# Moving the odd weight unit's low-half split of the gate/up loops from VectorE to GpSimd

**Trace summary.** How to read it: one execution, slowest core, us unless ns; L and a number is a source line. 1 busy time by engine, 2 the same in 40 slices (tenths; PEclk the granted TensorE clock), 3 DMA queues, 4 the chain that set the end, 5 groups by cost and what they waited for, 6 DMA issues and landing times. The chain is left out here.

```text
span 2695.1 us, 34657 instructions
## 1 busy us (share of the span) xinstructions
PE 2481.1 (92%) x12230; PEld 2089.1 (78%) x12230; DVE 1328.3 (49%) x1931; ACT 903.3 (34%) x1244; POOL 438.6 (16%) x268
## 2 busy tenths in 40 slices
PE   2999998888789999989999999997988979899998
PEld 2888877777678888779997888875777877788886
DVE  6555424566555553243335555324756755433322
ACT  2333223444433332221112333223544553333321
POOL 2000021333100000211110000112544540000011
PEclk9999998999589999999999999998998978899999
DMA  6555432433136554334445555434545441223232
GB/s 221 188 192 189 136 109 93 129 109 112 49 110 191 189 190 138 100 105 140 140 140 173 193 186 172 135 92 144 143 122 131 129 116 32 77 95 101 94 94 85
DMA packets 117535, 356.09 MB, mean 132 GB/s; under 512 B 14672, under 2 KB 23248, under 8 KB 117328
## 3 DMA queue, kind: packets, MB, share of 16 engines
q1 hardware_dynamic: 110544, 329.88, 39.5%
q0 software_dynamic: 6912, 25.17, 2.6%
HBM read 327.73 MB, written 27.26 MB: 132 GB/s over the span
## 5 line engine op out<-in xcount | busy, mean ns | idle before, releaser
L256 PE MATMUL ps<-h_hi,w_hi 128*128 128x512 f32 x2048 | 820.3, 401 | 35.2 <-DVE h_lo L585 25.6
L251 DVE TENSOR_TENSOR w_lo<-w_raw,w_hi 128x1024 fp32r<-128x1024 f32 x337 | 438.8, 1302 | 780.8 <-ACT w_hi L247 780.7
L257 PE MATMUL ps<-h_lo,w_hi 128*128 128x512 f32 x2048 | 810.2, 396 | 0.0
L258 PE MATMUL ps<-h_hi,w_lo 128*128 128x512 f32 x2048 | 809.3, 395 | 0.0
L247 ACT CAST w_hi<-w_raw 128x1024 fp32r<-128x1024 f32 (+1 forms) x384 | 394.9, 1028 | 869.5 <-PE ps L258 866.9
L256 PEld LDWEIGHTS ps<-h_hi,w_hi 128*128 128x128 f32 x2048 | 393.2, 192 | 127.1 <-issue 41.8
L258 PEld LDWEIGHTS ps<-h_hi,w_lo 128*128 128x128 f32 x2048 | 392.1, 191 | 84.0
L257 PEld LDWEIGHTS ps<-h_lo,w_hi 128*128 128x128 f32 x2048 | 393.2, 192 | 77.7
L251 POOL TENSOR_TENSOR w_lo<-w_raw,w_hi 128x1024 fp32r<-128x1024 f32 (+1 forms) x47 | 94.6, 2013 | 1577.6 <-ACT w_hi L247 1577.6
L256 PE MATMUL ps<-act_hi,w_hi 128*128 128x512 f32 x704 | 276.6, 393 | 6.4 <-POOL w_lo L251 6.3
L258 PE MATMUL ps<-act_hi,w_lo 128*128 128x512 f32 x704 | 274.2, 389 | 0.0
(11 more groups left out here) (84 smaller groups left out, 2707.1 us busy)
## 6 DMA issues: line engine op xcount, KB each, us to landing
w_raw<-gate_up SPq DMA_DIRECT2D x176, 512.0 KB, 3.7
ada_raw<-ada SPq DMA_DIRECT2D x160, 512.0 KB, 4.5
w_raw<-down SPq DMA_DIRECT2D x80, 512.0 KB, 3.6
w_raw<-kv_w SPq DMA_DIRECT2D x48, 512.0 KB, 3.5
w_raw<-mixa_w SPq DMA_DIRECT2D x32, 512.0 KB, 3.8
w_raw<-mixb_w SPq DMA_DIRECT2D x32, 512.0 KB, 3.8
k_raw<-kb SPq DMA_DIRECT2D x64, 192.0 KB, 5.0
q_raw<-qb SPq DMA_DIRECT2D x64, 192.0 KB, 4.0
```

Source lines behind the costliest of these rows:

```text
L251: eng.tensor_tensor(w_lo[:, slot, 0:n], w_raw[:, slot, 0:n], w_hi[:, slot, 0:n].bitcast(F32), ALU.subtract).then_inc(w_lo_done[slot], 2)
L256: nc.tensor.matmul(out_ap, l_hi, r_hi, start=start, stop=False, skip_group_check=skip)
L257: nc.tensor.matmul(out_ap, l_hi, r_lo, start=False, stop=False, skip_group_check=skip)
L258: return nc.tensor.matmul(out_ap, l_lo, r_hi, start=False, stop=stop, skip_group_check=skip)
```

**Old kernel.**

- time, median of 3 runs: 2696.81 us (2692.48 to 2697.39)
- profiled execution: time, span: 2696.81 us, 2695.1 us
- PE busy: 2481.1 us (92%)
- PE weight load busy: 2089.1 us (78%)
- DVE busy: 1328.3 us (49%)
- ACT busy: 903.3 us (34%)
- POOL busy: 438.6 us (16%)
- mean granted TensorE clock: 0.951
- w_lo splits on DVE: 337, 438.8 us busy, mean 1302 ns
- w_lo splits on POOL: 47, 94.6 us busy, mean 2013 ns over two shapes

**Computes.**

```python
D_MODEL, SEQ, DEPTH = 1024, 512, 2
D_FF = 2816

def swiglu(h, w_gate, w_up, w_down):
    return (jax.nn.silu(h @ w_gate) * (h @ w_up)) @ w_down

def reference(...):
    for layer in range(DEPTH):
        ...
        mod = (c_act @ ada_w[layer] + ada_b[layer]).reshape(B, N_SUBLAYERS, 3, D)
        h = modulate(rms_norm(x, norm_g[layer, 0]), mod[:, 0, 0], mod[:, 0, 1])
        x = x + 0.5 * mod[:, 0, 2][:, None, :] * swiglu(h, ffn_w_gate[layer, 0], ffn_w_up[layer, 0], ffn_w_down[layer, 0])
        ... # moba or dilated mixer
        h = modulate(rms_norm(x, norm_g[layer, 2]), mod[:, 2, 0], mod[:, 2, 1])
        x = x + 0.5 * mod[:, 2, 2][:, None, :] * swiglu(h, ffn_w_gate[layer, 1], ffn_w_up[layer, 1], ffn_w_down[layer, 1])
    return rms_norm(x, final_g)
```

**Modification.** In each FFN's gate/up loop the low split of unit `u + 3` is taken out of VectorE's program and put into GpSimd's as a loop of 22 splits ahead of those of the down projection. Semaphores and buffers are the same.

```diff
@@ pool_ffn
             u0 = UNIT0[f"ffn{f}"]
             d0 = u0 + 2 * FT
+            with pool.Fori(0, FT) as i:
+                w_split_lo(pool, i * 2 + u0 + 3, 1)
             n_u = len(DOWN_KS)
@@ dve_ffn
                     nc.vector.tensor_tensor(prod[:, b, :], ps[:, 2 * b + 1, :], silu_g[:, b, :],
                                             ALU.mult).then_inc(pair_free, 1)
-                    w_split_lo(dve, u + 3, 1)
                     dve.wait_ge(act_hi_done, t + FT * f + 1)
                     at = slice(t, t + 1) if isinstance(t, int) else bass.ds(t, 1)
                     nc.vector.tensor_tensor(act_lo[:, at, :], prod[:, b:b + 1, :],
```

**Outcome.** The edit cost 0.74% of the run time.

| | before | after |
|---|---|---|
| time, median of 7 runs | 2692.48 us (2684.49 to 2697.39) | 2710.64 us (2707.55 to 2715.49) |
| ratio | | 1.0074, 95% interval 1.0055 to 1.0092 |
| profiled execution | 2696.81 us, clock 0.951 | 2703.8 us, clock 0.955 |

The change makes the kernel slower by 0.74%, or 20 us (15 to 25), where 47 us were forecast.

A forecast was written before the change was run, and what follows sets the result against it. TensorE was taken to set the pace in the gate/up loops. Stalls of 42 and 7 us plus perhaps 2 us elsewhere gave 2697 + 51 = 2748 us, shaded to 2744 us for first passes waiting anyway; range 2708 to 2772 us.

The forecast's parts named there:

- nothing to gain: Gate/up loops: VectorE's split is hidden under TensorE's 5.43 us weight units, so removing it saves nothing on the path.
- the passes that lose: Gate/up loops: the 40 of 88 passes with a table load stall; the others lose perhaps 2 us in all.
- the split that is not slowed: Table-load passes: GpSimd's 2.37 us split ends at 5.30 us at best, a tie or loss of some 0.2 us.
- the slowing of the split: Table-load passes: VectorE's overlapping operations stretch GpSimd's split to some 3.5 us, ending 6.4 us after release in 30 passes.
- these two terms: Table-load stalls: about 1.4 us in 30 passes, 42 us; in the last FFN about 0.7 us in 10, 7 us.
- the factor 1.6: GpSimd's slowdown beside VectorE additions at kernel start (2.06 instead of 1.26 us), applied to the split after about 0.5 us alone.

**Why the prediction had the direction right and the size wrong.**

**What causes the slowdown.** In 40 of the 88 gate/up passes ScalarE loads a table of 1.28 us before its silu, and so rounds the odd weight unit later. The low-half split of that unit comes next, and TensorE needs it. Counted from the release (the moment at which ScalarE may go on because TensorE has finished a unit), the first weight load of the next unit is due at 4.95 us, ahead of the end of a unit of 5.43 us. VectorE's split of 1.23 us was ready at 4.16 us. GpSimd's takes 2.39 us and is ready at 5.36 us, so the weight load begins 0.47 us late and TensorE stands. Each such pass costs 0.39 us, the four gate/up loops (from the first silu to the last) 15.5 us. With the table loads taken out of the loop, and all 88 splits on GpSimd, the time was that of before (ratio 1.0009); with GpSimd splitting only in every second pass, among them all that have a load, the whole loss of the loops was there (15.5 us; ratio 1.0077).

**Right: nothing to gain.** The forecast said that VectorE's split was hidden, so that removing it would save nothing. With no table load in the loop, so that no pass is late, FFN 0's loop took 233.1 us with the splits on GpSimd and 233.0 us with them on VectorE.

**Right: the passes that lose.** The forecast named the 40 passes with a table load, and let the others lose next to nothing, perhaps 2 us. 40 new waits of weight loads came, and with GpSimd splitting only in the passes without a load the loops kept the 231.6 us of before.

**Right in kind, too small: the split that is not slowed.** The forecast let it end at 5.30 us after the release if nothing slowed it, for a tie or a loss of some 0.2 us. It ended at 5.36 us and cost 0.39 us: the matmul that waited began 0.24 us late, and the next one came 0.34 instead of 0.23 us after it. The forecast's 0.2 us does not fit its own sum either: a stall of 1.4 us for an end at 6.4 us puts the deadline at 5.0 us, and an end at 5.30 us then costs 0.3 us.

**Wrong: the slowing of the split.** This is the step that failed. The forecast let VectorE's act_lo (the low half of the activations) and its adaLN addition stretch the split to some 3.5 us, for a stall of 1.4 us in 30 passes (42 us) and 0.7 us in 10 (7 us). The split kept its 2.39 us, so these two terms came to 11.6 and 3.9 us. The forecast took the factor 1.6 from the kernel's start, where GpSimd's additions took 2.06 instead of 1.26 us and VectorE's 2.10 instead of 1.28, and read it as both engines running slower side by side. The question not asked was which engine begins first. At the start both engines add without a pause and begin in turn (VectorE at 18.33, GpSimd at 19.49, VectorE at 20.53, GpSimd at 21.69 us), so that each addition begins while one of the other engine runs, and all of them are stretched. In the passes with a table load the split begins 0.54 us ahead of act_lo: GpSimd runs at full pace, act_lo is held, 2.40 us instead of 0.69, and the adaLN addition behind it begins only 0.47 us after the split's end. With the adaLN addition placed so that it begins 0.44 us ahead of the split, it was the other way round: the addition 1.28 us as ever, the split 3.08 us, each late pass of FFN 0 to 2 0.7 us dearer, and the time 2731.08 us (ratio 1.015). The stretching of act_lo itself cost nothing: with all 88 at 2.4 us and no table load the ratio was 1.0009.

The Trainium skill, page "SBUF — State Buffer", section "Who interferes with whom", has it as "Issue order, not op shape, decides who blocks"; its section "SBUF: two separate sides" says that an operation of VectorE with two SBUF inputs and a GpSimd operation that reads SBUF take turns, and the one that starts first runs through. The trace agrees: with the split first, act_lo goes from 0.69 to 2.40 us and the split stays at 2.39; with the addition first, the split goes from 2.39 to 3.08 us and the addition stays at 1.28.

**Luck.** The measured 2710.64 us lies just inside the stated range of 2708 to 2772 us, but not by the forecast's mechanism. The loops alone would bring 2692.48 us to 2708.0 us, the very edge of the range; what lifts the time into it is the part below that no run explains.

**What stays open.** The loops account for 15.5 of the 20 us (15 to 25). With GpSimd splitting only in the passes without a load, the loops were unchanged and the ratio was still 1.0031 (1.002 to 1.0041), some 8 us outside the loops. The time outside the loops goes with the clock that TensorE was granted: over the seven profiles, the stretch from FFN 2's last silu to FFN 3's first takes 630.5 to 633.5 us where the mean clock of the execution is 0.952 to 0.958, and 636.0 to 641.3 us where it is 0.948 to 0.951, whichever engine splits. The ten executions of that kernel had a clock of 0.946 to 0.952, against 0.949 to 0.957 before, which by the times of before is worth some 5 of the 8 us. Whether the edit brings the lower clock, or the runs differ by chance, is not shown; nor is it shown where the remaining 4 to 5 us of the change itself lie.

**What to carry to other kernels.**

Before an operation goes to a slower engine, add up its chain from the release to the end in the latest kind of pass, not in the mean one, and hold it against the time at which the consumer's weight load wants it, not against the end of the unit: here an end 0.07 us ahead of the unit's (5.36 against 5.43 us), but 0.41 us behind the 4.95 us of the weight load, was a loss of 0.39 us, in 40 passes. Where operations of two engines hold each other up, as these did, ask for each overlap which one begins first: here that one paid nothing, and the one that began second paid most of what was left of the first. So let the operation on the path begin first, and leave the waiting to one that nobody needs soon.

**What the runs showed of the hardware that was not expected.**

Two operations that read two SBUF operands each, one on VectorE and one on GpSimd, did not slow each other evenly. The first to begin kept its time (split 2.39 us, addition 1.28 us); the second grew by a little less than what was left of the first. Act_lo began with 1.85 us of the split to go and grew by 1.71 us (0.69 to 2.40), and ended 0.55 us behind it; the split began with 0.84 us of the addition to go and grew by 0.69 us (2.39 to 3.08), and ended 2.24 us behind it. So in both orders the second ended about its own length, less some 0.15 us, behind the first. The profile shows the held operation as busy from its start, so the wait stands in its duration.

The loss of a late pass is not the late start of one matmul. The weight load began 0.47 us late and the matmul behind it 0.24 us late, 0.11 us more went by before the pace of 0.23 us was back, and the loops lost 0.39 us a pass.
